# A decoder step on one core: the projection's bank moved behind the values and the turning of weights on TensorE

## What was changed

In the loop over the steps on TensorE, the last bank of the step (in steps 1 to 44 the only one) is issued behind the values and the turning of weights, and no longer between the scores and the values. Nothing else is changed: not the order on the other engines, nor buffers, nor semaphores.

```diff
@@ -1626,8 +1626,6 @@
                         bank(z)
                     if s < N:
                         score(s)
-                    for z in banks[s][-1:]:
-                        bank(z)
                     for n in turned_in(s - 1):
                         if first(n):
                             values_new(n)
@@ -1636,6 +1634,8 @@
                         if first(n):
                             turn_new(n)
                         turn(n)
+                    for z in banks[s][-1:]:
+                        bank(z)
 
             @block.scalar
             def _(act):
```

## The computation

```python
proj = _rmsnorm(x, g) @ w            # prompt: 1024 x 1024 times 1024 x 3072
qa, ka, va, qb, kb, vb = jnp.split(proj, cuts, axis=-1)

# sample, stick-breaking heads: all 4096 past keys and values, read through a page table
z = jnp.einsum('bqhd,bkhd->bhqk', q, k) * (q.shape[-1] ** -0.5) + sb_bias
log_1m = jnp.where(mask, jax.nn.log_sigmoid(-z), 0.0)
excl = lax.cumsum(log_1m, axis=3, reverse=True) - log_1m
a = jnp.where(mask, jnp.exp(jax.nn.log_sigmoid(z) + excl), 0.0)
o_a = jnp.einsum('bhqk,bkhd->bqhd', a, v)

# sample, dilated heads: for each (window, dilation), the softmax over the gathered
# positions of the window, combined by the softmax denominators
logits = jnp.einsum('bthd,btmhd->bhtm', q32, kg) * scale + bias.T[:, None, :]
o = jnp.einsum('bhtm,btmhd->bthd', p, vg)
```

## The kernel as it stood

| | before |
|---|---|
| time, median of 3 (lowest, highest) | 2119.9 us (2119.01, 2123.24) |
| profiled execution: its own time, its span | 2119.96 us, 2118.1 us |
| mean granted TensorE clock | 0.923 |
| TensorE matmul busy | 1802.3 us (85%) |
| VectorE busy | 940.4 us (44%) |
| ScalarE busy | 565.2 us (27%) |
| GpSimd busy | 521.9 us (25%) |
| matmuls of the banks, three kinds of 384 | 159.1 + 153.7 + 153.6 us |
| matmuls of the values (x2688) | 98.8 us |

### One profiled run, no edit

How to read it: one execution, slowest core, us unless ns; L and a number is a source line. 1 busy time by engine, 2 the same in 40 slices (tenths; PEclk the granted TensorE clock), 3 DMA queues, 4 the chain that set the end, 5 groups by cost and what they waited for, 6 DMA issues and landing times. The chain is left out here.

```text
span 2118.1 us, 39095 instructions
## 1 busy us (share of the span) xinstructions
PE 1802.3 (85%) x17442; PEld 1565.7 (74%) x17442; DVE 940.4 (44%) x858; ACT 565.2 (27%) x927; POOL 521.9 (25%) x391
## 2 busy tenths in 40 slices
PE   6659689988789846888877596999999999999997
PEld 5447467766567634655655596999999999999997
DVE  2238347746467125777765846412122212122123
ACT  2202022202122116666664302302111111112022
POOL 0133446644465300000000213121111211122210
PEclk7889789998899967999989798999999999999999
DMA  7768779988799684121001502344333434333422
GB/s 232 237 230 321 271 271 404 413 351 320 268 365 408 233 339 172 41 80 41 11 11 62 207 1 87 132 140 139 139 119 119 138 119 158 119 119 119 159 98 94
DMA packets 112773, 385.73 MB, mean 182 GB/s; under 512 B 15064, under 2 KB 44248, under 8 KB 100568
## 3 DMA queue, kind: packets, MB, share of 16 engines
q0 software_dynamic: 39936, 251.41, 31.5%
q1 hardware_dynamic: 65912, 129.77, 17.5%
q10 hardware_dynamic: 6800, 2.68, 0.6%
HBM read 348.64 MB, written 102.04 MB: 213 GB/s over the span
## 5 line engine op out<-in xcount | busy, mean ns | idle before, releaser
L637 POOL TENSOR_TENSOR mlp_w_lo<-mlp_raw,mlp_w_hi 128x2048 fp32r<-128x2048 f32 x30 | 138.3, 4609 | 586.5 <-ACT mlp_w_hi L683 586.5
L1778 DVE STREAM_TRANSPOSE sa_kT<-sa_k_in 128x2048 f32<-128x2048 f32 x64 | 144.3, 2291 | 143.0 <-PE sa_s L1507 142.6
L796 DVE TENSOR_TENSOR xT<-xT,mlp_acc 128x1088 f32<-128x1088 f32 x64 | 82.3, 1286 | 279.1 <-PE mlp_acc L378 279.1
L378 PE MATMUL mlp_acc<-n_hi,mlp_w_hi 128*128 128x272 f32 x1024 | 171.9, 290 | 20.9 <-POOL mlp_w_lo L354 16.3
L1498 PE MATMUL sa_acc<-n_hi,sa_wh 128*128 128x512 f32 x384 | 159.1, 414 | 23.3 <-POOL sa_wl L1433 23.3
L378 PE MATMUL mlp_acc<-mlp_h_hi,mlp_w_hi 128*128 128x272 f32 x1024 | 170.6, 288 | 4.0 <-DVE mlp_h_lo L792 4.0
L378 PE MATMUL mlp_acc<-n_lo,mlp_w_hi 128*128 128x272 f32 x1024 | 171.1, 289 | 0.0
L378 PE MATMUL mlp_acc<-n_hi,mlp_w_lo 128*128 128x272 f32 x1024 | 170.6, 288 | 0.0
L378 PE MATMUL mlp_acc<-mlp_h_lo,mlp_w_hi 128*128 128x272 f32 x1024 | 169.7, 287 | 0.0
L378 PE MATMUL mlp_acc<-mlp_h_hi,mlp_w_lo 128*128 128x272 f32 x1024 | 169.7, 287 | 0.0
L378 PEld LDWEIGHTS mlp_acc<-n_hi,mlp_w_hi 128*128 128x128 f32 x1024 | 145.0, 189 | 22.3 <-POOL mlp_w_lo L354 16.5
(11 more groups left out here) (180 smaller groups left out, 2991.2 us busy)
## 6 DMA issues: line engine op xcount, KB each, us to landing
out<-in_cache_win_k POOLq DMA_DIRECT2D x16, 2040.0 KB, 8.6
out<-in_cache_win_v POOLq DMA_DIRECT2D x16, 2040.0 KB, 8.7
mlp_raw<-in_w_up SPq DMA_DIRECT2D x16, 1024.0 KB, 11.8
mlp_raw<-in_w_down SPq DMA_DIRECT2D x16, 1024.0 KB, 11.0
fi_w<-in_w_in SPq DMA_DIRECT2D x24, 512.0 KB, 8.3
sa_wr<-in_w_in SPq DMA_DIRECT2D x24, 512.0 KB
qkvT<-sa_out SPq DMA_DIRECT2D x48, 256.0 KB, 5.4
na_rows_in<-qkvT SPq DMA_DIRECT2D x16, 512.0 KB, 7.3
```

The source lines that it names most:

```text
L378: last = pe.matmul(out[:, b, 0:BW], w[:, k, w_cols], x[:, k, b * BW:(b + 1) * BW], start=(k == 0 and part == 0), stop=(k == kn - 1 and par ...
L637: pool.tensor_tensor(out=ring.lo[:, n % 2, :], in0=ring.raw[:, n % 2, :], in1=ring.hi[:, n % 2, :].bitcast(F32), op=ALU.subtract).then_inc ...
L796: dve.tensor_tensor(in_banks(xT[:, c, :]), in_banks(xT[:, c, :]), acc[:, c % 2, :, 0:BW], ALU.add).then_inc(added, 1)
L1778: dve.transpose(kT[:, x % KT, :, :].rearrange("p x (j k) -> p j x k", k=32), k_in[:, x % KS, :, :].rearrange("p j (x d) -> p j x d", d=32) ...
```

## Measured

The kernel now needs 3.0% more time.

| | before | after |
|---|---|---|
| time, median of 4 (lowest, highest) | 2120.49 us (2119.01, 2123.24) | 2184.9 us (2181.0, 2194.75) |
| ratio, 95% interval | | 1.0303 (1.0274 to 1.0332) |
| span of the profiled execution | 2118.1 us | 2179.2 us |
| mean granted TensorE clock | 0.923 | 0.904 |
| last product of values in the merged stage starts | 733.4 us | 799.3 us |

The change made the kernel slower by 64.4 us. In the profiled executions the merged stage ends 66 us later and the span is 61 us longer, so the whole loss lies in this stage; what follows it took 5 us less.

A forecast was written before the change was run, and what follows sets the result against it. In dense stretches of the merged stage TensorE (92 to 94% busy) and the DMA engines (0.94 to 1.02) bound the kernel together. +44 us of waits and up to -5.7 us at the end sum to about +38 us: 2158 us, 2122 to 2205.

The forecast's parts named there:

- the lost lead: Merged stage: values follow the scores 5.7 us earlier, while GpSimd's first value load leaves at 655.33 in either order.
- 1.2 us for each of 37 steps, +44 us: Merged stage, the 37 or so steps holding values: TensorE waits 1.2 us more per step for value loads, +44 us.
- the 10.4 us from issue to landing: Value loads in a dense stretch: 10.4 us to landing, part of it queueing that shrinks with fewer bytes outstanding.
- The end of the stage: up to -5.7 us: End of the merged stage: a bank between the last two rounds of values covers their loads, up to -5.7 us.
- The other side, about 2114 us: Value loads: queueing alone makes the 10.4 us, only the last bank's cover is left, about 2114 us; chance of faster 0.13.
- The rival, the bank beside the scores: Experiments' rival B: bank beside the next scores, VectorE evicts it late, holding up the keys; no chance given.

## Afterwards

### Why the prediction was right in direction and range, and too small in size

The forecast was 2158 us (2122 to 2205), slower with a chance of 0.80; measured were 2184.9 us against 2120.49, +64.4 us for a forecast of +38.

- **The main cause was named and is shown: the value loads stood behind key loads and left too late.** The prediction said that value loads cannot leave earlier, because GpSimd issues the key loads of the step first and these wait for keys turned after the scores. With the values moved up to the scores, the products of values waited 118 us for their loads against 65 us before. With the order of issue on GpSimd turned round, values ahead of the keys and of the low part of the weights, and nothing else, the changed kernel took 2105.9 us, 79 us less, and the waits fell to 51 us. With only the low part of the weights put behind the values it took 2179.65 us: it is the key loads in front that matter. Whether a value load gains more from leaving earlier or from standing ahead of 2 MB of keys in the queue was not separated by a run of its own; the times to landing speak for the first, for with the values issued first they were no shorter (10.6 us in the dense stretch) than before the change (10.4 us). One row was read too far: the second key load of the step from 646.28 on left with `[2.11 <-issue]`, which names nothing that it waited for, and 1.75 us after the keys were turned (at 652.00). One step on, at 664.24, it does wait for them, `[1.25 <-DVE sa_kT L1778]`.
- **The loss follows the distance between scores and values.** The prediction put the lost lead at the bank's 5.7 us. With half of the bank put back in front of the values the kernel took 2150.58 us, with the bank moved behind the values but not behind the turning 2194.9 us. So the place behind the turning is not needed for the loss; the 10 us by which that kernel is slower than the changed one are not explained.
- **The mis-sized term: 1.2 us for each of 37 steps, +44 us.** The waits alone rose by 53 us, 1.4 us a step, and that is net of what the last rounds saved. They were not spread as the sum has them: in the dense stretch from 340 to 390 us the values stood 5.3 and 4.3 us in every second step and not at all in the steps between. The forecast was a lead (from the issue of a load to the moment at which TensorE wants it) of 5.5 us in each step; for the first load of a step it was 4.7 us in every second step there and about 10 us in the others. The estimate that part of the 10.4 us from issue to landing would vanish with less outstanding came true in its size, for it fell to 6.7 us; its cause is not shown. With the low part of the weights moved behind the value loads, at the same DMA share in that stretch (0.93 against 0.94), it was 8.8 us. By the fit of the Trainium skill ("DMA: Bandwidth & Descriptors", section "Anatomy of one DMA — SWDGE (gpsimd) path": some 2.0 us plus the bytes at 436 GB/s) a load of 0.5 MB would take 3.2 us, an estimate. No run here shows one without queueing; both medians lie above it, as they would with queueing, which does not test it.
- **The missing term: the clock, +12 us net.** The prediction counted waits and left out what they do to the work behind them. The stage's 7008 matmuls kept TensorE busy 521.6 us before and 533.1 us after, at a granted clock of 0.92 and 0.86. The comparison understates the clock, for the new order also has less busy time at the same clock. This is the stage with the values issued first, where TensorE's order is that of the changed kernel:

```profile
120.00:723.00 603.00, 509.95 (x7008) 402.51 (x7008) 338.15 (x319) 115.09 (x263) 300.61 (x272) 0.92 0.88 334
```

  Against this kernel the changed one had 59 us more idle time on TensorE, and its matmuls took 23 us more. The stretch with waits, and the one behind it, of the changed kernel:

```profile
680.50:688.90 8.40, 3.38 (x65) 1.58 (x56) 5.95 (x6) 1.57 (x4) 6.26 (x8) 0.69 0.94 369
689.00:695.00 6.00, 6.00 (x29) 5.05 (x26) 0.00 (x0) 1.60 (x3) 1.76 (x2) 0.88 1.00 412
```

  In the first stretch TensorE was busy 3.4 of 8.4 us, the clock was at its lower level, 1.2 GHz, for part of that (0.69 on average) and still at the start of the bank behind it (0.88), whose first matmul took 0.78 us where the later ones took 0.40. The Trainium skill tells of this under "TensorE: Matmul & The Clock Gate", section "HAM oscillation — how this bites in real kernels": waits for DMA between bursts of matmuls send the clock back to half speed. This trace agrees, with 0.69 in that stretch and 1.00 in the dense stretches of the kernel before.
- **The end of the stage: up to -5.7 us.** Right. Before, the last four products of values stood 0.75 + 2.46 + 0.66 + 0.40 = 4.3 us, the first 0.75 of it for ScalarE and the rest for their loads; after, a bank stands in front of them, and they ran in one piece (1.94 us).
- **The other side, about 2114 us if the shorter lead cost nothing,** did not come with the change. With the order of issue turned round as well the kernel took 2105.9 us, 15 us less than before, but not by that way alone: the stage was 17 us shorter, 11.6 us of it less busy time of TensorE at the same granted clock (0.92) and 5.4 us less idle time. Why the busy time is less stays open.
- **The rival, the bank beside the scores.** VectorE waits 265 us for banks after the change, against 33 us before, the largest new wait on its side, but that is not what the loss comes from. In one step of the trace after the change it moved the bank out at 668.39 and then still waited 0.42 us for the scores before it turned keys; its waits for scores ahead of turning keys fell from 142.6 to 18.8 us, so more than half of the new wait for banks stands in their place. With values issued first it still waits 130.2 us for banks in a kernel that is faster than before. With the eviction taken out of the way of the keys the kernel took 2212.93 us, no better, though that kernel had a new wait of 34.6 us elsewhere.

### What to carry to other kernels

When one engine issues the loads of two consumers in program order, the order in which the consumers release their buffers on another engine is part of the schedule: move a consumer, and move its loads with it. In this kernel, moving the values ahead of the bank cost 64 us by itself, moving their loads ahead of the keys' and of the low part of the weights by itself cost 66 us, and both together gained 15 us. To judge a reordering, take each load's lead from the timeline, from its issue to its use one cycle later, over two steps and not one, and compare it with its time to landing; and add to each new wait of TensorE what the lower clock then costs the work behind it, here 23 us on 59 between the two kernels that differ in the order of issue alone.

### What the runs showed that was not expected

A long time to landing says little by itself. In the dense stretch from 330 to 420 us the value loads took 10.6 us to land in the fastest kernel and 6.7 us in the changed one, which is 79 us slower:

```profile
sa_v_in<-in_cache_sb_v,v_rows POOLq DMA_INDIRECT x31, 10.6
```

The DMA share in the stretch from 320 to 420 us was 1.02 in the one and 0.94 in the other. Here the kernel with the fuller queue had the slower loads and the shorter time, because its loads left early enough. Both medians again go by a part of the loads, 7 of 31 and 23 of 28.
